# First x loaded ahead of the weights, and part of the last final products made by ScalarE and GpSimd

### Which function is being tuned?

```python
def _rmsnorm(x, g):
    y = xf * lax.rsqrt(jnp.mean(xf * xf, axis=-1, keepdims=True) + EPS)
    return (y * g.astype(jnp.float32)).astype(x.dtype)

def _layer(x, c, ...):
    mod = jax.nn.silu(c) @ w_ada + b_ada
    shift, scale, gate = jnp.split(mod[:, None, :], 3, axis=-1)
    h = _rmsnorm(x, norm_g) * (1 + scale) + shift
    p = h @ w_in
    ...
    return x + gate * (merged @ w_out), ...

y_prompt = _rmsnorm(xp, final_g)
y_sample = _rmsnorm(xs, final_g)
```

### What was edited?

At the start, SyncE loads both tiles of x's first half before modulation tiles 2 and 3, and GpSimd issues its first weight tile only once that x is in. ScalarE squares both tiles before it converts weights; TensorE makes both mean squares before any modulation product; VectorE makes both roots before it touches the modulation. At the end, the final products of tile 0 and of the first four chunks of tile 1 of the second half are no longer made by VectorE: ScalarE multiplies x by `final_g` (`xg`), behind the squares of the tile, and GpSimd multiplies by one over the root (`fg`), after its last weight tile. The stores wait for `fg` where they waited for `fy`.

```diff
--- before.py
+++ after.py
@@ -98,6 +98,11 @@
     return None
 
 
+def on_gpsimd(ti, kc):
+
+    return ti == 0 or (ti == 1 and kc < KC // 2)
+
+
 def share(i, n, items):
 
     return range(i * items // n, (i + 1) * items // n)
@@ -151,14 +156,12 @@
 
     def steps(self):
         self.mark("scb")
-        self.ada(0, 0)
         self.sums(0, 0, 0, "side")
-        self.marks(("wqa", "wqd"), 2)
-        self.ada(0, 2)
-        self.ada(0, 1)
-        self.marks(("wqa", "wqd"), 3)
-        self.ada(0, 3)
         self.sums(0, 0, 1, "side")
+        for t in range(4):
+            if t >= 2:
+                self.marks(("wqa", "wqd"), t)
+            self.ada(0, t)
         for kc in range(KC):
             self.tmp("hx", (0, 0, 0, kc), ("h", 0, 0, 0, KC - 1))
             self.mark("hx", 0, 0, 0, kc)
@@ -343,7 +346,9 @@
         marks(("ms", "rstd"), self.nl, 1, last)
         for ti in range(len(tiles)):
             for kc in range(KC):
-                mark("fy", 1, ti, kc)
+                if on_gpsimd(ti, kc):
+                    mark("xg", ti, kc)
+                mark("fg" if on_gpsimd(ti, kc) else "fy", 1, ti, kc)
 
 
 class Prog:
@@ -548,14 +553,12 @@
                 e.matmul(bk[:, 0:n], self.ones[:, :], got("sq", "sq", l, h, ti, kc)[:, 0:n],
                          start=kc == 0, stop=kc == KC - 1).then_inc(S["p_sq"], 1)
 
-        e.wait_ge(*at("scb"))
-        ada(0, 0)
         e.wait_ge(S["ones_set"], 1)
         mean_square(0, 0, 0, range(KC), "side")
-        ada(0, 2)
-        ada(0, 1)
-        ada(0, 3)
         mean_square(0, 0, 1, range(KC), "side")
+        e.wait_ge(*at("scb"))
+        for t in range(4):
+            ada(0, t)
 
         for l in range(nl):
             for h in range(2):
@@ -742,13 +745,12 @@
 
         e.wait_ge(S["cc_in"], 16)
         e.activation(out=self.rings["tmp"][1][:, 0:KC * N1], in_=self.rings["tmp"][0][:, 0:KC * N1], func=AF.Tanh, scale=0.5).then_inc(S["c_tanh"], 1)
-        for kc in range(KC):
-            square(0, 0, 0, kc)
+        for ti in range(2):
+            for kc in range(KC):
+                square(0, 0, ti, kc)
         for t in (2, 3):
             e.wait_ge(S["wq_in%d" % t], 16)
             e.activation(out=self.wq[t - 2][:, 0:2048].rearrange("p (a b) -> p a b", a=2), in_=self.xT[:, 4 * t - 8:4 * t - 6, HALF:SEQ], func=AF.Copy).then_inc(S["wqa"], 1)
-        for kc in range(KC):
-            square(0, 0, 1, kc)
         e.wait_ge(*at("mod", 0, 1))
         e.wait_ge(S["d_mod"], 1)
         for kc in range(4, KC):
@@ -839,6 +841,13 @@
                     for ti in range(len(tiles)):
                         for kc in range(KC):
                             square(nl, 1, ti, kc)
+                        for kc in range(KC):
+                            if on_gpsimd(ti, kc):
+                                if kc == 0:
+                                    e.wait_ge(*at("sq", nl, 1, ti, KC - 1))
+                                c0, n, n_p = tiles[ti]
+                                x = self.xT[:, kc, HALF + c0:HALF + c0 + n]
+                                e.activation(out=x, in_=x, func=AF.Identity, bias=0.0, scale=self.col(O_FG + kc)).then_inc(S["xg"], 1)
 
 
 
@@ -949,23 +958,23 @@
         e.wait_ge(S["cols_in"], 16)
         e.tensor_scalar(out=self.bah[:, :, :], in0=self.colsT[:, O_BA:O_BA + L * 24].rearrange("p (l c) -> p l c", l=L)[:, :, 16:24], scalar1=0.5, scalar2=None, op0=ALU.mult)
         step(e.tensor_tensor(out=self.pbs[:, :], in0=self.colsT[:, O_PB:O_PB + 16], in1=self.colsT[:, O_PS:O_PS + 16], op=ALU.mult), "d_start")
-        modulation(0, 0)
         for piece in range(3):
             root(0, 0, 0, "side", piece)
         for kc in range(KC):
             t = tile("tmp", "hx", 0, 0, 0, kc)
             e.tensor_tensor(out=t[:, :], in0=self.xT[:, kc, 0:512], in1=self.rstd[:, 0:512], op=ALU.mult).then_inc(S["hx"], 1)
+        for piece in range(3):
+            root(0, 0, 1, "side", piece)
+        modulation(0, 0)
+        modulation(0, 1)
         for t in (2, 3):
             e.wait_ge(S["wq_in%d" % t], 16)
             e.tensor_copy(out=self.wq[t - 2][:, 2048:4096].rearrange("p (a b) -> p a b", a=2), in_=self.xT[:, 4 * t - 6:4 * t - 4, HALF:SEQ]).then_inc(S["wqd"], 1)
-            modulation(0, 2 if t == 2 else 1)
-        modulation(0, 3)
+            modulation(0, t)
         for kc in range(4):
             e.wait_ge(*at("hx", 0, 0, 0, kc))
             e.tensor_scalar(out=self.hT[:, kc, 0:512], in0=got("tmp", "hx", 0, 0, 0, kc)[:, :], scalar1=self.gsP[:, kc:kc + 1], scalar2=self.modT[:, 0, kc, 0:1],
                             op0=ALU.mult, op1=ALU.add).then_inc(S["h"], 1)
-        for piece in range(3):
-            root(0, 0, 1, "side", piece)
         for kc in range(KC):
             scaled(0, 0, 1, kc)
 
@@ -1228,12 +1237,10 @@
                         if ti and j == 4:
                             for piece in range(3):
                                 root(nl, 1, ti - 1, "bank", piece)
-                        if ti and j >= 4 and ti < last:
-                            final(1, ti - 1, 2 * j - 8)
-                            final(1, ti - 1, 2 * j - 7)
                 e.wait_ge(*at("xw", l, h, KC - 1, last))
                 for kc in range(KC):
-                    final(1, last - 1, kc)
+                    if not on_gpsimd(last - 1, kc):
+                        final(1, last - 1, kc)
                 for piece in range(3):
                     root(nl, 1, last, "bank", piece)
                 for kc in range(KC):
@@ -1246,6 +1253,8 @@
         for k, f in sorted(self.P.fill.items(), key=lambda kv: kv[1]):
             if f >= NSLOT:
                 e.wait_ge(*self.at(*self.P.fill_end[f - NSLOT]))
+            if k == ("a", 0, 0):
+                e.wait_ge(S["x_in1"], 16)
             if k == ("m", 0, 0, T_V):
                 e.wait_ge(S["wq_in3"], 16)
             src = d["wa"][k[1], k[2], :, :] if k[0] == "a" else d["wm"][k[1], k[3], :, :]
@@ -1258,6 +1267,15 @@
                 e.wait_ge(*self.at("p_mx", k[1], 1, 3, len(TILES[1]) - 1))
                 e.dma_start(out=self.wsT[:, :, :], in_=d["sguw"][k[1] + 1, :, :, :]).then_inc(S["ws_in"], 16)
 
+        for ti, (c0, n, n_p) in enumerate(TILES[1]):
+            for kc in range(KC):
+                if on_gpsimd(ti, kc):
+                    if kc == 0:
+                        e.wait_ge(*self.at("rstd", self.nl, 1, ti))
+                    x = self.xT[:, kc, HALF + c0:HALF + c0 + n]
+                    e.wait_ge(*self.at("xg", ti, kc))
+                    e.tensor_tensor(out=x, in0=x, in1=self.rstd[:, c0:c0 + n], op=ALU.mult).then_inc(S["fg"], 1)
+
 
 
     def sp(self, e):
@@ -1266,10 +1284,10 @@
         yp = d["yp"].rearrange("k p t -> p k t")
         e.dma_start(out=self.rings["tmp"][0][:, 0:KC * N1].rearrange("p (a b) -> p a b", a=KC), in_=d["cc"][:, :, :]).then_inc(S["cc_in"], 16)
         e.dma_start(out=self.colsT[:, :], in_=d["cols"][:, :]).then_inc(S["cols_in"], 16)
-        e.dma_start(out=self.xT[:, :, 0:512], in_=xp[:, :, 0:512]).then_inc(S["x_in0"], 16)
+        for ti in range(2):
+            e.dma_start(out=self.xT[:, :, 512 * ti:512 * ti + 512], in_=xp[:, :, 512 * ti:512 * ti + 512]).then_inc(S["x_in%d" % ti], 16)
         for t in (2, 3):
             e.dma_start(out=self.xT[:, 4 * t - 8:4 * t - 4, HALF:SEQ], in_=d["wa"][0, t, :, :].rearrange("p (a b) -> p a b", a=4)).then_inc(S["wq_in%d" % t], 16)
-        e.dma_start(out=self.xT[:, :, 512:1024], in_=xp[:, :, 512:1024]).then_inc(S["x_in1"], 16)
         e.dma_start(out=self.mask[:, :], in_=d["mask"][:, :]).then_inc(S["mask_in"], 16)
         e.dma_start(out=self.ident[:, :], in_=d["ident"][:, :]).then_inc(S["ident_in"], 16)
         for l in range(self.nl):
@@ -1309,7 +1327,7 @@
             for ti, (c0, n, n_p) in enumerate(TILES[h]):
                 x0 = h * HALF + c0
                 for q in range(2):
-                    e.wait_ge(*at("fy", h, ti, 4 * q + 3))
+                    e.wait_ge(*at("fg" if h and on_gpsimd(ti, 4 * q + 3) else "fy", h, ti, 4 * q + 3))
                     e.dma_start(out=yp[:, 4 * q:4 * q + 4, x0:x0 + n_p], in_=self.xT[:, 4 * q:4 * q + 4, x0:x0 + n_p]).then_inc(S["y_out"], 16)
                     outs += 16
         e.dma_start(out=d["ys"][:, :, :], in_=self.xT[:, :, SEQ:SEQ + NS]).then_inc(S["y_out"], 16)
```

### What did one profiled run look like?

The page is one execution under the profiler, slowest core; times in us unless marked ns, Lnnn a source line. Parts: engine busy times, 40 slices in busy tenths (PEclk is TensorE's granted clock), DMA queues, the critical chain, the costliest instruction groups (busy, mean ns, idle before and its releaser), DMA issues.

```text
span 2393.9 us, 43720 instructions; the slowest of 8 cores (2390.4 to 2393.9 us)
## 1 busy us (share of the span) xinstructions
PE 2319.7 (97%) x14172; PEld 1292.8 (54%) x14172; DVE 1641.6 (69%) x3315; ACT 838.6 (35%) x1564; POOL 100.3 (4%) x191
## 2 busy tenths in 40 slices
PE   2999999999999999999999999999999999999996
PEld 0444446666644445666654444566664444466663
DVE  3776677866757667776676667776676756767776
ACT  2343333433334323343233333343333432334331
POOL 0000000000000000000000000000000000000000
PEclk7999999999999999999999999999999999999998
DMA  9764575654555355565444546455444433444452
GB/s 229 148 126 76 89 123 93 89 98 83 87 97 87 71 89 99 95 104 85 83 86 83 95 80 114 75 91 99 87 82 82 76 72 71 93 86 68 96 106 72
DMA packets 54412, 225.56 MB, mean 94 GB/s; under 512 B 14960, under 2 KB 22000, under 8 KB 30896
## 3 DMA queue, kind: packets, MB, share of 16 engines
q0 software_dynamic: 26928, 192.43, 47.7%
q1 hardware_dynamic: 27264, 30.35, 4.3%
HBM read 405.14 MB, written 12.00 MB: 174 GB/s over the span
## 4 chain that ended last, share of the span: by engine, by line
PE 93%; DVE 3%; DMA 2%; SPq 1%; issue 1%; ACT 0%; DVEq 0%; ACTq 0%; POOLq 0%
PE bk L525 64%; PE bk L677 13%; PE bk L695 9%; PE bk L577 5%; DMA sb_xT<-xp 1%; PE side L539 1%; SPq L1271 1%; PE bk L626 1%; PE bk L640 1%; DVE sb_xT L918 0%; DMA sb_slot<-wa 0%; DVE sb_nwb L868 0%; DVE sb_rstd L869 0%; DVE sb_nwb L867 0%; ACT sb_hT L740 0%
## 5 line engine op out<-in xcount | busy, mean ns | idle before, releaser
L525 PE MATMUL bk<-sb_hT,sb_slot 128*128 128x512 bf16 (+2 forms) x8960 | 1658.6, 338 | 1.3 <-DVE sb_tmp L873 0.7
L525 PEld LDWEIGHTS bk<-sb_hT,sb_slot 128*128 128x128 bf16 x8960 | 872.7, 98 | 687.7 <-issue 5.8
L831 ACT ACTIVATE sb_tmp<-bk 128x512 f32<-128x512 f32 (+2 forms) x480 | 247.2, 515 | 694.4 <-PE bk L525 631.1
L1159 DVE SCALAR_TENSOR_TENSOR sb_tmp<-sb_tmp,bk 128x512 f32<-128x512 f32 (+2 forms) x480 | 277.4, 583 | 298.4 <-PE bk L677 256.6
L695 PE MATMUL bk<-sb_mg,sb_slot 128*128 128x512 bf16 (+2 forms) x1280 | 228.7, 341 | 0.0
L695 PEld LDWEIGHTS bk<-sb_mg,sb_slot 128*128 128x128 bf16 x1280 | 126.4, 99 | 100.0
L1252 POOL DMA_DIRECT2D sb_slot<-wm x160 | 85.7, 536 | 1950.0 <-PE bk L525 1403.0
L785 ACT ACTIVATE sb_tmp<-sb_zbuf,sb_colsT 128x512 f32<-128x512 f32 (+2 forms) x80 | 58.2, 728 | 231.8 <-DVE sb_zbuf L1018 231.8
L677 PE MATMUL bk<-sb_yA,sb_slot 128*128 128x384 bf16 (+2 forms) x640 | 137.8, 338 | 0.0
L677 PE MATMUL bk<-sb_yB,sb_slot 128*128 128x384 bf16 (+2 forms) x640 | 137.8, 338 | 0.0
L677 PE MATMUL bk<-sb_yC,sb_slot 128*128 128x384 bf16 (+2 forms) x640 | 137.8, 338 | 0.0
(11 more groups left out here) (122 smaller groups left out, 1639.4 us busy)
## 6 DMA issues: line engine op xcount, KB each, us to landing
sb_slot<-wm POOLq DMA_DIRECT2D x160, 1024.0 KB, 10.3
sb_slot<-wa POOLq DMA_DIRECT2D x22, 1024.0 KB, 9.4
sb_xT<-xp SPq DMA_DIRECT2D x2, 2048.0 KB, 29.5
sb_xT<-wa SPq DMA_DIRECT2D x2, 2048.0 KB, 32.3
yp<-sb_xT SPq DMA_DIRECT2D x4, 1024.0 KB, 10.8
sb_xT<-xp SPq DMA_DIRECT2D x2, 1536.0 KB, 28.8
yp<-sb_xT SPq DMA_DIRECT2D x4, 768.0 KB, 3.5
sb_lnv<-lnv SPq DMA_DIRECT2D x8, 256.0 KB, 13.2
```

Of the source, the lines that this page charges most:

```text
L525: ins = e.matmul(bk, weights(kc), self.hT[:, kc, c0:c0 + wd], start=kc == 0, stop=kc == KC - 1)
L831: e.activation(out=gt[:, 0:n], in_=got("bank", "p_gt", *k)[:, 0:n], func=AF.Tanh, scale=0.5).then_inc(S["gt"], 1)
L1159: e.scalar_tensor_tensor(out=gt[:, 0:n], in0=gt[:, 0:n], scalar=1.0, in1=got("bank", "p_br", *k)[:, 0:n], op0=ALU.add, op1=ALU.mult).then_ ...
```

### How fast was the old version?

| | |
|---|---|
| time, median of 3 runs (lowest, highest) | 2396.91 us (2395.53, 2398.87) |
| the profiled execution: its time, its span | 2395.63 us, 2393.9 us |
| spans of the 8 cores | 2390.4 to 2393.9 us |
| mean granted TensorE clock of the cores | 0.988 to 0.996 |
| TensorE busy | 2319.7 us, 97% |
| VectorE busy | 1641.6 us, 69% |
| ScalarE busy | 838.6 us, 35% |
| GpSimd busy | 100.3 us, 4% |
| weight tiles by GpSimd's queue, issue to landing | 160 of layers' weights, median 10.3 us |
| x by SyncE's queue, 2 MB each, issue to landing | 2, median 29.5 us |

### What happened to the run time?

The edit hardly moved the run time (-0.39%).

| | time, us | ratio to the kernel before, 95% interval |
|---|---|---|
| before | 2396.91 (median of the first 3 runs; 2394.4 to 2398.9 over five) | |
| with the change | 2387.1 (median of 3 runs, 2386.6 to 2387.9) | 0.9961 (0.9946 to 0.9975) |

Four of the change's seven runs had a die at a lower TensorE clock (2444 to 2825 us) and are left out of every time and ratio here, as such runs of the kernel before and of the experiments are.

What follows compares the result with a forecast made beforehand. TensorE is busy between the two ends, so only those count: the wait for the projection's weights at the start, VectorE's chain at the end. 2396.9 less 12.5 (6.5 plus 6.0) gives 2384.4 us, range 2379 to 2391.

Steps and rivals of the forecast that it cites:

- 6.5 us at the start: First projection's start: gain of 61.06 less 55.5, plus the 0.90 us wait for tile 1.
- 6.0 at the end: VectorE's chain at the end: 6.4 us of products removed, less 0.4 us for disturbance by GpSimd.
- The last modulation weights come at 44.8 us instead of 38.2: Start, hardware queue: last adaLN weights delayed 6.6 us by 2.1 MB of x; h of tile 0 ready about 51.5.
- The projection's weights, asked for behind them at 45.3 us, land 6.7 to 13.7 us later, say at 55.5: Start, software queue: issue 45.3 instead of 38.7 us, landing 52 to 59 us; this wait ends last.
- The projection waits because ScalarE's program has the squares of x's second tile in front of h of tile 0: Start: h's second half made at 58.00 us, modulation ready about 48.5; x landed 53.75, projection began 61.06.
- What the hold on GpSimd's queue does: Start, slower case: projection's weights 16 us late, start about 68; with GpSimd's slow products 2404 us; slower overall 0.02.
- TensorE and ScalarE have slack at the end, and GpSimd's products stay off the path: End: GpSimd's eight products of tile 0 have some 20 us before the last store.
- the 2.5 us that the prediction allowed: End: GpSimd's eight tile 0 products stay off the path up to 2.5 us each.
- the 6.4 of twelve products of 0.53 us: End: VectorE loses eight products of tile 0 and four of tile 1, 0.53 us each, 6.4 us.
- 0.4 us are taken off for VectorE being disturbed by GpSimd: End: allowance for GpSimd disturbing VectorE, lowering the gain there from 6.4 to 6.0 us.

### Why was the prediction right, and where its sum was too large?

The main cause of the measured 9.3 us: at the start the layers' stream of matmuls begins earlier, by 5.5 us on the slowest core and 4.6 us in the mean, because x is in and both of its roots are made while the modulation weights are still coming; and at the end VectorE's chain is 3.5 us shorter, because twelve final products left it. Each part alone gave its share: with the start alone changed the kernel took 2390.0 us, 0.25% less (6.0 us), with the end alone 2392.3 us, 0.16% less (3.8 us).

The prediction said 2384.4 us, 12.5 less, from 6.5 us at the start and 6.0 at the end. Direction and both places were right, the time lies in its range, and the sum was 3 us too large. Point by point:

- **The last modulation weights come at 44.8 us instead of 38.2, by the 6.6 us that the second tile of x takes.** Right: they landed at 44.95 us on the slowest core. With GpSimd's queue not held back they landed at 45.2 us too, so the hold has no part in this.
- **The projection's weights, asked for behind them at 45.3 us, land 6.7 to 13.7 us later, say at 55.5, and that wait ends last.** Right in kind: asked for at 45.48, landed 11.66 us later at 57.15, and the chain of waits of the slowest core goes through them. The guess within the range was 1.6 us short. The gain at the start was 5.5 us on the slowest core, not 6.5: the projection began at 57.39 us, 1.9 later than the 55.5 of the sum, and 0.9 us came back that the sum did not have, since it now runs in one piece in 16.10 us, where its halves took 9.97 and 7.07. Most of that 0.9 is the clock: it was granted at 0.50 for the first 3.5 us both times, but then at 0.65 for the next 3.5 us before and at 0.86 for the next 3.1 us after. So that the start came within 1 us is in part luck. The sum was worked out on the latest of the eight cores, the one that the metric goes by; in the mean over the cores the projection began 2.6 us earlier (58.6 to 56.0), and a wait of 1.6 us between its halves went.
- **The projection waits because ScalarE's program has the squares of x's second tile in front of h of tile 0.** The weak step of the argument, though its number was not harmed. That wait is the one that the trace names, but not the one that set the end: with nothing changed but ScalarE's order, h of tile 0 ahead of those squares, the kernel took 2398.3 us (ratio 1.0009), the second half of the projection starting at 72.0 us as before. What set the start was the landing of x's second tile at 53.75 us and the 18 us of work behind it. The sum held because loading x first took both away.
- **What the hold on GpSimd's queue does.** The prediction saw only a risk in it (modulation weights of that queue, and the projection's behind them, up to 16 us late). They were not: the last of that queue's modulation weights were in at 43.2 us, ahead of SyncE's at 44.95. The hold is in fact needed for the start's gain: without it the whole change took 2390.4 us instead of 2387.1, the second projection began at 76.3 us in the mean, where the kernel before had 76.4, and the second root ended at 49.7 us instead of 36.1, behind the last modulation weights instead of 9 us ahead of them.
- **TensorE and ScalarE have slack at the end, and GpSimd's products stay off the path.** Right. GpSimd took 0.96 us for one product of 384 columns, under the 2.5 us that the prediction allowed. With its products cut to one column VectorE's stretch between the first and the third root fell from 27.67 us (before) to 21.43, 6.24 us less, near the 6.4 of twelve products of 0.53 us.
- **0.4 us are taken off for VectorE being disturbed by GpSimd.** This is the term that failed. It is 2.7 us: VectorE's stretch from the first to the third root is 24.13 us with GpSimd's products at full width and 21.43 with one column each, all else alike. The chain at the end gained 3.54 us instead of 6.0. The 0.4 was taken from no row; in the trace before GpSimd makes no products.

How GpSimd disturbs VectorE can be read from the trace after. Held up were the 16-column addition of two SBUF tensors (0.38 us at the median instead of 0.18, 0.71 at most), one shift of the root's first guess (1.13 us instead of 0.36) and, by 0.2 us in all, the four final products; the larger additions out of PSUM, with one SBUF tensor as input, kept their 0.47 us. The additions end less than 0.1 us behind the end of a GpSimd instruction, the shift 0.2 us. The Trainium skill, in "SBUF — State Buffer", section "Who interferes with whom", states such a rule: VectorE and GpSimd share one pair of ports, under an exclusive lock; an instruction of VectorE with two SBUF inputs contends with one of GpSimd that reads SBUF, and against VectorE in a mode that uses two ports whoever issues first has the pair for its whole instruction, while the other is fully blocked. The trace agrees in the kind of the additions and in the moment of release. The shift has one SBUF input; it took 0.36 us where the root's products of as many columns take 0.56, and that it ran in a two-port mode is inferred from this. That GpSimd's width is the cause is shown by the run with one column; that the ports are the way is argued, since no run here tests them by themselves. By that rule the price does not grow with VectorE's own instruction but with GpSimd's, up to 0.96 us here; the most that one instruction lost was 0.77.

### What carries over to other kernels?

Moving work off the engine that sets the end is worth the time of that work less what the helper costs the engine in return; where GpSimd is the helper of VectorE, count VectorE's instructions with two SBUF inputs or in a fast mode that fall beside it, and charge each with up to one GpSimd instruction, above all the short ones that wait for each other (2.7 of 6.2 us here). When loads compete, the order pays through the work that can be done meanwhile: here the last weights landed at 45 us with and without the hold on the second queue, but with it x landed 13 us earlier and its roots were done before them. What needs long processing should land first, and it can take holding back a second queue. A wait that the trace names in front of the bottleneck engine is worth nothing if the next wait is only made longer (here from 0.90 to 6.11 us); follow the chain to what would end it next.

### What did the runs show of the hardware?

- GpSimd's product of two SBUF tensors, 384 f32 columns: 0.96 us, where VectorE needed 0.53 for two products in one instruction. The Trainium skill, "GPSIMD Engine Reference", section "Engine selection", calls GpSimd about twice as slow with two inputs; here it is 0.96 / 0.53 = 1.8 times. One column took 0.15 us (1.17 / 8).
- With both queues at work from the start x's first tile landed at 24.9 to 26.3 us on the eight cores, with GpSimd's queue held back at 12.5 to 13.6 us; the last modulation weights landed at 45 us either way.
- A wait of TensorE of 6.1 us in the middle of the projection was followed by a fall of the granted clock from 1.00 to a mean of 0.72 in the wait and of 0.58 over the 4 us behind it, that is for most of them at the lower of the two levels, 1.2 GHz, and the 32 matmuls behind it took 1.65 us longer (8.72 us against 7.07). In the kernel before, waits of 0.90 to 2.33 us at the same place on the eight cores left those matmuls at 7.07 us, and the clock behind a wait of 0.90 and one of 2.33 at 1.00.
